# Half of the down product of a mixture-of-experts layer in three f16 passes, its result evacuated by ScalarE alone

## The chip, the cores and the metric

The kernel runs on one core of one Trainium2 chip. The metric is the device time of one execution in microseconds (us). An execution covers one whole step of the decoder: 1024 prompt tokens and 64 sample tokens, 1088 in all, padded to 1152 (9 blocks of 128).

## The reference, cut to what matters

One decoder layer: norm, projections, gated linear attention beside a causal convolution, output projection, residual; then a hierarchical mixture of experts; then a gated embedding and a final norm. All arrays are fp32. The part that the change touches is the mixture of experts, 4 groups of 8 experts, D_MODEL 1024, EXPERT_FF 256, two experts to each token:

```
for gi in range(N_GROUPS):
    hg = jax.nn.silu(jnp.einsum('nd,edf->nef', x, w_gate[gi])) * jnp.einsum('nd,edf->nef', x, w_up[gi])
    y = y + jnp.einsum('nef,efd->nd', hg * combine[:, gi, :, None], w_down[gi])
```

## The kernel before, in words

Up to about 528 us the kernel computes the attention, the convolution, the output projection and the routing. Then comes the expert stage, then (from about 907 us) the gated embedding with the final norm.

**The expert stage** works in tiles. Tile t holds up to 128 routed rows of one expert. The first NE = 32 tiles are one for each expert; experts with more than 128 rows get further ones, `count` of them, known only at run time (five in this case, so 37 tiles). Buffers are double, indexed by s = t % 2. For each tile:

- POOL gathers the rows of the normed input by index into `xg` (`gather`, L779) and later scatters the tile's result rows `yt` to DRAM `yrows` (`scatter`, L783). Both go through POOL's DMA queue. In `expert_io` (L786) the order is: wait for the transposes of tile t + 1, gather t + 3, wait for the result of tile t (`y_a` and `y_v`), scatter t. So the gather of tile t + 3 stands behind the scatter of tile t - 1.
- SP loads the weights: gate and up, 2 MB in two halves (`load_gu`, L597), of tile t + 4 once the two halves of the raw buffer have been split for t + 2 (`ws_lo`); down, 1 MB (`load_dn`, L603), of tile t + 2 once the down product of tile t is done (`y_ps`). In `expert_io` (L624) they stand in one queue, gate and up of t + 4, then down of t + 2.
- Gate and up weights are split into two f16 parts, a high and a low one, four quarters to a tile: ScalarE (ACT) copies fp32 to f16 (L1074), VectorE (DVE) subtracts that from the fp32 (L1574). The transposed rows are split in the same way (`xgT_out`, L1078 on ACT, L1578 on DVE). The product is then made of three f16 passes (high*high, high*low, low*high; `PASSES`, L1740).
- TensorE (PE) runs `expert(t, s)`: `gate_up(t)` (L2028, 24 f16 matmuls of 512 columns into bank 2 + s), `turn_xg(t + 1)` (L2015, 8 transposes), `down(t - 1)` (L2046) and `turn_h(t)` (L2035, 2 transposes into bank 5).
- `down` is two halves of 512 columns (banks 6 and 7), each 2 fp32 matmuls. It waits for `hT`, for the down weights and for the bank's last evacuation.
- ACT runs `silu(t)` (L1082), `xgT_out(t + 1)`, two quarters of the split of t + 2, `y_half(t - 1)` (L1088, bank 6), two more quarters. DVE runs `glu(t)` (L1602), `xgT_out(t + 1)`, two quarters, `hT_out(t)` (L1606, 256 columns of the transposed hidden values from PSUM to SBUF), `y_half(t - 1)` (L1612, bank 7), two quarters.

From tile 30 on other loops run. `expert_extra` handles the extra tiles; there `follow` puts the quarters of the next tile around `xgT_out`, on ACT all four ahead of `y_half`, on DVE two of them behind `hT_out`.

After the last tile PE tells `moe_done` and begins `project_p` (L2094). SP loads the weights of the embedding gate (L639) once the last `gate_up` is done; the results are read back (L667) once the last scatter has landed.

Of the kernel before, what the change touches and what calls it, by code (L numbers as in the profile page):

```python
# [8 lines left out]
F16 = mybir.dt.float16  # L9
I32 = mybir.dt.int32  # L10
ACT = mybir.ActivationFunctionType
# [3 lines left out]
P = 128  # L15
D = 1024
# [20 lines left out]
NE = G * E  # L37
FC = FF // P
# [89 lines left out]
def landed(t, s):  # L128

    return 8 * (t - s) + 16  # L130
# [7 lines left out]
def late(n, k):  # L138

    return not isinstance(n, int) or n >= k  # L140
# [13 lines left out]
def bass_decoder_step(nc, a, o):  # L154

    with ExitStack() as ctx:
        arena = ctx.enter_context(nc.sbuf_tensor("arena", [P, 40888], F32))
        psum = ctx.enter_context(nc.psum_tensor("psum", [P, 8, 512], F32))

        def at(start, *shape):  # L160

            n = int(np.prod(shape))
            v = arena[:, start:start + n]
            if len(shape) == 2:
                v = v.rearrange("p (a b) -> p a b", b=shape[1])
            elif len(shape) == 3:
                v = v.rearrange("p (a b c) -> p a b c", b=shape[1], c=shape[2])
            return v
# [7 lines left out]
        def sb(name, *shape, dt=F32, parts=P):  # L176
            return ctx.enter_context(nc.sbuf_tensor(name, [parts, *shape], dt))

        def sem(name):
            return ctx.enter_context(nc.semaphore(name))  # L180
# [67 lines left out]
        wdn = [at(w + KC * 2 * FF, FC, D) for w in (R3, R4)]  # L248
# [3 lines left out]
        yt = [at(RT + D * s, D) for s in range(2)]  # L252
        sil = [at(R3 + 8320 + FF * s, FF) for s in range(2)]
        hg = at(R3 + 8832, FF)
        hT = at(R4 + 7600, FC, P)
# [39 lines left out]
        qkT = sb("qkT", 2 * HP, P)  # L295
        PT = sb("PT", H, P)
        St = sb("St", HP, DV)
        Smid = sb("Smid", HP, 2 * DV)
# [2 lines left out]
        osq = sb("osq", 2, H)  # L301
        ostd = sb("ostd", 2, H)
        orst = sb("orst", 2, H)
        og = [at(RT + 2304, VW), v_sb[1][:]]
        wproj = [[th[:], qk[:]], [PT[:].rearrange("p a b -> p (a b)"), v_sb[0][:]]]
        pT = [*[side[1][:, PC * j:PC * (j + 1), :] for j in range(KC // PC)],
# [124 lines left out]
        dn_in = [sem(f"dn_in{s}") for s in range(2)]  # L431
# [9 lines left out]
        hT_rdy = sem("hT_rdy")  # L441
        y_ps = sem("y_ps")
        y_a = sem("y_a")
        y_v = sem("y_v")
        y_out = [sem(f"y_out{s}") for s in range(2)]
        y_all = sem("y_all")
        y_zero = sem("y_zero")
# [244 lines left out]
        def _(pl):  # L692
# [52 lines left out]
            for b in range(NB):  # L745
                x = pl.tensor_scalar(km[:, b, :], qk[:, QW:2 * QW], C["seqone"][:, b:b + 1], None, ALU.mult)
# [22 lines left out]
            for s in range(2):  # L769
                x = pl.memset(xg[s], 0.0)  # L770
# [15 lines left out]
            def expert_io(t, s):  # L786
                pl.wait_ge(xgT_ps, t + 2)
                gather(t + 3, 1 - s, ids[:, t + 3:t + 4])
                if t == 0:
                    pl.wait_ge(idy_rdy, 1)  # L790
                pl.wait_ge(y_a, t + 1)
                pl.wait_ge(y_v, t + 1)
                scatter(t, s, idy[:, t:t + 1])

            gather(0, 0, ids[:, 0:1])
# [8 lines left out]
            def scatter_extra(t, s):  # L804
                pl.wait_ge(y_out[s], landed(t, s) - 16)
                hold(pl, passed)
                pl.tensor_copy(idw[s][:], idy[:, bass.ds(t, 1)]).then_inc(idw_rdy, 1)
                pl.wait_ge(idw_rdy, t - NE + 2)
                pl.wait_ge(y_a, t + 1)
                pl.wait_ge(y_v, t + 1)  # L810
                hold(pl, passed)
                scatter(t, s, idw[s][:])

            with pl.If(count == 0):
                pl.wait_ge(y_a, NE)
                pl.wait_ge(y_v, NE)
                scatter(NE - 1, 1, idy[:, NE - 1:NE])

            def expert_extra(t, s):
# [18 lines left out]
        def _(act):  # L838
# [231 lines left out]
            def split_gu(t, s, q):  # L1070
                if q % (QS // 2) == 0:
                    act.wait_ge(gu_in[s][q // (QS // 2)], landed(t, s))
                part = slice(QK * q, QK * (q + 1))
                act.activation(wsp[s][0][:, part], wgu[s][:, part], ACT.Copy).then_inc(ws_hi, 1)  # L1074
# [9 lines left out]
            def y_half(t, s):  # L1084
                act.wait_ge(y_ps, t + 1)
                if late(t, 2):
                    act.wait_ge(y_out[s], 8 * (t - s))
                act.activation(yt[s][:, 0:512], psum[:, 6, :], ACT.Copy).then_inc(y_a, 1)  # L1088

            def expert(t, s):  # L1090
                silu(t, s)
                xgT_out(t + 1, 1 - s)
                split_gu(t + 2, s, 0)
                split_gu(t + 2, s, 1)
                if late(t, 1):
                    y_half(t - 1, 1 - s)
                split_gu(t + 2, s, 2)
                split_gu(t + 2, s, 3)

# [13 lines left out]
            silu(NE - 2, 0)  # L1113
            xgT_out(NE - 1, 1)
            y_half(NE - 3, 1)
            act.wait_ge(pos_rdy, 1)
            count = act.value_load(plan[0:1, EXTRA + 2:EXTRA + 3], min_val=0, max_val=EXTRA)
            silu(NE - 1, 1)
            with act.If(count > 0):
                follow(NE, 0)  # L1120
            y_half(NE - 2, 0)
            with act.If(count == 0):
                y_half(NE - 1, 1)

            def expert_extra(t, s):
                silu(t + NE, s)
                with act.If(count > t + 1):
                    follow(t + NE + 1, 1 - s)
                y_half(t + NE - 1, 1 - s)
                with act.If(count == t + 1):  # L1130
                    y_half(t + NE, s)

# [78 lines left out]
        def _(dve):  # L1211
# [213 lines left out]
            for b in range(NB):  # L1425
                dve.wait_ge(SU_ps, b + 1)
                for m, side_rows in SIDES:
                    x = dve.tensor_tensor(s0[side_rows, b], psum[side_rows, 5 + b % 3, :]  # L1428
                                          .rearrange("q (p m v) -> q p m v", m=2, v=DV)[:, :, m, :], s0[side_rows, b], ALU.add)
# [94 lines left out]
            for m in range(2):  # L1524
                x = dve.tensor_tensor(M12[:, m].rearrange("p n (g e) -> p n g e", e=E), over(ohg, E),
                                      oh[m].unsqueeze(2).to_broadcast([P, NT, G, E]), ALU.mult)
# [30 lines left out]
            for m in range(2):  # L1557
                t = slice(m * NT, (m + 1) * NT)
# [42 lines left out]
                dve.wait_ge(sil_rdy, t + 1)  # L1601
                dve.tensor_tensor(hg, sil[s], psum[:, 2 + s, FF:2 * FF], ALU.mult).then_inc(hg_rdy, 1)  # L1602

            def hT_out(t):
                dve.wait_ge(hT_ps, t + 1)
                dve.tensor_copy(hT, psum[:, 5, 0:FF].rearrange("p (a b) -> p a b", b=P)).then_inc(hT_rdy, 1)  # L1606

            def y_half(t, s):
                dve.wait_ge(y_ps, t + 1)
                if late(t, 2):  # L1610
                    dve.wait_ge(y_out[s], 8 * (t - s))
                dve.tensor_copy(yt[s][:, 512:D], psum[:, 7, :]).then_inc(y_v, 1)  # L1612

            def expert(t, s):
                glu(t, s)
                xgT_out(t + 1, 1 - s)
                split_gu(t + 2, s, 0)
                split_gu(t + 2, s, 1)
                hT_out(t)
                if late(t, 1):  # L1620
                    y_half(t - 1, 1 - s)
                split_gu(t + 2, s, 2)
                split_gu(t + 2, s, 3)

# [5 lines left out]
            experts(dve, expert)  # L1630
            glu(NE - 2, 0)
            xgT_out(NE - 1, 1)
            hT_out(NE - 2)
            y_half(NE - 3, 1)
            dve.wait_ge(pos_rdy, 1)
            count = dve.value_load(plan[0:1, EXTRA + 2:EXTRA + 3], min_val=0, max_val=EXTRA)
            glu(NE - 1, 1)
            with dve.If(count > 0):
                follow(NE, 0)
                hT_out(NE - 1)  # L1640
                split_gu(NE, 0, 2)
                split_gu(NE, 0, 3)
                y_half(NE - 2, 0)
            with dve.If(count == 0):
                hT_out(NE - 1)
                y_half(NE - 2, 0)
                y_half(NE - 1, 1)

            def expert_extra(t, s):
                glu(t + NE, s)  # L1650
                with dve.If(count > t + 1):
                    follow(t + NE + 1, 1 - s)
                    hT_out(t + NE)
                    split_gu(t + NE + 1, 1 - s, 2)
                    split_gu(t + NE + 1, 1 - s, 3)
                    y_half(t + NE - 1, 1 - s)
                with dve.If(count == t + 1):
                    hT_out(t + NE)
                    y_half(t + NE - 1, 1 - s)
                    y_half(t + NE, s)  # L1660

            extra(dve, count, expert_extra)

# [74 lines left out]
        def _(pe):  # L1738
            ident = C["ident"]
            PASSES = [(0, 0), (0, 1), (1, 0)]  # L1740
# [24 lines left out]
            for part in range(2):  # L1765
                for q in range(2):
                    x = conv_part(0, 0, part, range(4 * q, 4 * q + 4))
# [5 lines left out]
            for part in range(2):  # L1773
                for q in range(2):
                    x = conv_part(0, 1, part, range(4 * q, 4 * q + 4))
# [143 lines left out]
            for part, src in enumerate([cT, csq]):  # L1919
                for c in range(CC):  # L1920
                    for b in range(NBLK):
                        if part and b == 0:
                            pe.wait_ge(csq_rdy, c + 1)
                        x = pe.matmul(psum[:, 3 * part + b, 0:BLK], C["ones"], src[:, c, b * BLK:(b + 1) * BLK],
                                      start=c == 0, stop=c == CC - 1)
# [110 lines left out]
                x.then_inc(hT_ps, 1)  # L2036

            def down(t, s):
                pe.wait_ge(hT_rdy, t + 1)
                pe.wait_ge(dn_in[s], landed(t, s))  # L2040
                if late(t, 1):
                    pe.wait_ge(y_a, t)
                    pe.wait_ge(y_v, t)
                for half in range(2):
                    for k in range(FC):
                        x = pe.matmul(psum[:, 6 + half, :], hT[:, k, :], wdn[s][:, k, half * 512:(half + 1) * 512],  # L2046
                                      start=k == 0, stop=k == FC - 1)
                x.then_inc(y_ps, 1)

            def expert(t, s):  # L2050
# [133 lines left out]
```

## Time and profile before

| | |
|---|---|
| median of 3 runs | 1051.69 us (1049.58 to 1054.59) |
| the profiled execution's own time | 1051.49 us |
| its span in the profile | 1049.7 us |
| mean granted clock of TensorE over the span | 0.961 of full speed |
| PE busy | 959.9 us, 91% |
| DVE busy | 720.1 us, 69% |
| ACT busy | 493.8 us, 47% |
| POOL busy | 207.7 us, 20% |
| bytes moved by DMA | 191.11 MB, mean 182 GB/s |

Busy shares are means over the span. PE's matmuls are pipelined and their ends are modelled, so a PE at 100% in a stretch says that it always had a matmul under way. The chain of work that ended last tells in each stretch what set the pace; its pieces add up without overlap. A waiting transfer is seen in the time from its issue to its landing.

### The profile page before, as it was taken

Reading aid. Unit: us, or ns where it says so; the run is one execution under the profiler, and the core shown is the slowest. Engines: PE = TensorE matmul, PEld = TensorE weight load, DVE = VectorE, ACT = ScalarE, POOL = GpSimd, SP = SyncE. Lnnn points to the kernel's source line nnn. Section 1 sums busy time; section 2 is a strip of 40 time slices with the busy share of each in tenths; the row PEclk is TensorE's granted clock in tenths of the full one; section 3 lists DMA queues with packets and bytes.
Section 4 is the critical chain, followed back from the end, with each engine's and each line's share of the span. In section 5 each row is a group of like instructions: output and inputs, shape, how many; then the busy total and the mean of one; then the engine's idle time right before and its main releaser. Section 6 shows DMA issues by size and latency. Waiting matters only on the chain.

```text
span 1049.7 us, 14296 instructions
## 1 busy us (share of the span) xinstructions
PE 959.9 (91%) x4824; PEld 526.0 (50%) x4824; DVE 720.1 (69%) x873; ACT 493.8 (47%) x783; POOL 207.7 (20%) x210
## 2 busy tenths in 40 slices
PE   3999899999998589998159999999999999999996
PEld 2766455555555445555125455555444455445442
DVE  6689977877764954443777777776776756467773
ACT  5533044344444433331425565565565555456774
POOL 2000234665004221110021212212212223100000
PEclk9999899999999699999569999999999999999998
DMA  7245320000007123224668999999999978722421
GB/s 279 100 149 153 16 7 1 1 0 0 0 1 226 41 70 116 76 74 183 247 229 327 393 354 360 343 371 370 375 363 364 356 291 321 255 89 77 162 82 60
DMA packets 57017, 191.11 MB, mean 182 GB/s; under 512 B 19713, under 2 KB 25490, under 8 KB 42258
## 3 DMA queue, kind: packets, MB, share of 16 engines
q1 hardware_dynamic: 46034, 172.76, 46.7%
q0 software_dynamic: 10944, 17.85, 4.6%
q8 instruction: 22, 0.36, 0.1%
q14 instruction: 17, 0.14, 0.0%
HBM read 181.50 MB, written 31.09 MB: 203 GB/s over the span
## 4 chain that ended last, share of the span: by engine, by line
PE 72%; DMA 12%; DVE 7%; issue 4%; ACT 3%; POOL 1%; SPq 0%; DVEq 0%; POOLq 0%; ACTq 0%
PE psum L1796 14%; PE psum L2028 11%; DMA arena<-xn,ids 9%; PE psum L2104 9%; PE psum L1942 9%; PE psum L1756 9%; PE psum L2046 6%; PE psum L2015 3%; PE psum L2094 2%; PE psum L1984 1%; DVE arena L1574 1%; DMA arena<-in_x 1%; ACT arena L1078 1%; DMA arena<-in_w_ple 1%; POOL yrows L783 1%
## 5 line engine op out<-in xcount | busy, mean ns | idle before, releaser
L2028 PE MATMUL psum<-arena 128*128 128x512 f16 x888 | 199.0, 381 | 4.4 <-DVE arena L1578 4.4
L1574 DVE TENSOR_TENSOR arena<-arena 128x1024 f16<-128x1024 f32 x148 | 174.2, 1217 | 2.9 <-ACT arena L1074 2.9
L1260 DVE SCALAR_TENSOR_TENSOR arena<-arena,wc (+1 forms) x120 | 161.4, 1345 | 10.4 <-DVE arena L1260 8.7
L1796 PE MATMUL psum<-arena 128*128 128x512 f16 (+1 forms) x864 | 152.0, 330 | 4.0 <-issue 4.0
L1074 ACT ACTIVATE arena<-arena 128x1024 f16<-128x1024 f32 x148 | 147.1, 1048 | 0.1
L2028 PEld LDWEIGHTS psum<-arena 128*128 128x128 f16 x888 | 87.1, 98 | 102.4 <-DVE arena L1578 5.0
L2046 PE MATMUL psum<-arena 128*128 128x512 f32 x296 | 133.2, 593 | 1.2 <-DVE arena L1612 1.2
L1796 PEld LDWEIGHTS psum<-arena 128*128 (+1 forms) x864 | 68.6, 98 | 80.2 <-issue 10.0
L1942 PE MATMUL psum<-arena 128*128 128x512 f16 x432 | 98.3, 385 | 1.2 <-DVE arena L1428 1.2
L2104 PE MATMUL psum<-arena 128*128 128x512 f16 x432 | 94.7, 379 | 0.0
L1756 PE MATMUL psum<-arena 128*128 128x384 f16 (+1 forms) x576 | 91.5, 322 | 0.8 <-DVE arena L1226 0.8
L783 POOL DMA_INDIRECT yrows<-arena,idy x31 | 35.0, 1130 | 237.7 <-DVE arena L1612 230.1
L2046 PEld LDWEIGHTS psum<-arena 128*128 128x128 f32 x296 | 53.4, 190 | 54.6 <-issue 54.5
L1756 PEld LDWEIGHTS psum<-arena 128*128 128x128 f16 x576 | 57.0, 99 | 33.8 <-issue 3.0
L1578 DVE TENSOR_TENSOR arena<-psum,arena 128x1024 f16<-128x1024 f32 x37 | 45.3, 1223 | 41.8 <-ACT arena L1078 41.8
L1082 ACT ACTIVATE arena<-psum 128x256 f32<-128x256 f32 x37 | 14.2, 385 | 118.4 <-PE psum L2028 118.4
L1942 PEld LDWEIGHTS psum<-arena 128*128 128x128 f16 x432 | 43.0, 101 | 50.3 <-issue 2.8
L2104 PEld LDWEIGHTS psum<-arena 128*128 128x128 f16 x432 | 42.3, 98 | 49.5 <-issue 0.6
L2015 PE MATMUL psum<-cst,arena 128*128 128x128 f32 x368 | 49.1, 277 | 10.6 <-DMA arena<-xn,ids 10.5
L1602 DVE TENSOR_TENSOR arena<-arena,psum 128x256 f32<-128x256 f32 x37 | 15.6, 421 | 60.9 <-ACT arena L1082 60.9
L1078 ACT ACTIVATE arena<-psum 128x1024 f16<-128x1024 f32 x37 | 37.8, 1023 | 38.5 <-PE psum L2015 38.5
L2015 PEld LDWEIGHTS psum<-cst,arena 128*128 128x128 f32 x368 | 43.0, 143 | 22.4 <-DMA arena<-xn,ids 15.1
(280 smaller groups left out, 1182.7 us busy)
## 6 DMA issues: line engine op xcount, KB each, us to landing
arena<-in_w_gu SPq DMA_DIRECT2D x74, 1024.0 KB, 8.8
arena<-in_w_dn SPq DMA_DIRECT2D x37, 1024.0 KB, 7.0
arena<-yrows SPq DMA_DIRECT2D x18, 512.0 KB, 4.7
side<-in_w_tok SPq DMA_DIRECT2D x16, 388.0 KB, 3.6
arena<-in_x SPq DMA_DIRECT2D x9, 512.0 KB, 4.4
side<-in_x SPq DMA_DIRECT2D x9, 512.0 KB, 4.0
xn<-arena SPq DMA_DIRECT2D x9, 512.0 KB, 2.8
out_y<-arena SPq DMA_DIRECT2D x9, 512.0 KB, 3.0
```

Source lines behind the costliest of these rows:

```text
L783: pl.indirect_dma_start(a["yrows"], bass.IndirectOffsetOnAxis(rows_of, 0), yt[s], None, bounds_check=2 * TOK - 1, oob_is_err=False).then_i ...
L1074: act.activation(wsp[s][0][:, part], wgu[s][:, part], ACT.Copy).then_inc(ws_hi, 1)
L1078: act.activation(xgT[s][0], psum[:, 0:2, :].rearrange("p a (b c) -> p (a b) c", c=P), ACT.Copy).then_inc(xgT_a, 1)
L1260: dve.scalar_tensor_tensor(acc, src, w[:, k:k + 1], acc, ALU.mult, ALU.add).then_inc(conv, 1)
L1574: dve.tensor_tensor(wsp[s][1][:, part], wgu[s][:, part], wsp[s][0][:, part], ALU.subtract).then_inc(ws_lo, 1)
L1756: x = pe.matmul(psum[:, 2 * b + part, 0:WIDE[b]], wcv[c % 2][w][:, k, col:col + P], xnT[m][:, k, b * BLK:b * BLK + WIDE[b]], start=k + w + ...
L1796: x = pe.matmul(out, xnT[w][:, k, bass.ds(n * P, P)], wtok[m][:, k, col:col + width], start=k + w + m == 0, stop=k == KC - 1 and w == 1)
L1942: x = pe.matmul(psum[:, 2 * j + half, :], catT[j][w][:, k, :], wout[m][:, k, half * 512:(half + 1) * 512], start=k + w + m == 0, stop=k == ...
L2015: x = pe.transpose(psum[:, k // 4, (k % 4) * P:(k % 4 + 1) * P], src[:, k * P:(k + 1) * P], ident)
L2028: x = pe.matmul(psum[:, 2 + s, :], xgT[s][w][:, k, :], wsp[s][m][:, k, :], start=k + w + m == 0, stop=k == KC - 1 and w == 1)
L2046: x = pe.matmul(psum[:, 6 + half, :], hT[:, k, :], wdn[s][:, k, half * 512:(half + 1) * 512], start=k == 0, stop=k == FC - 1)
L2104: x = pe.matmul(psum[:, 2 + 4 * j + half, :], x3T[j][w][:, k, :], wgate[k][m][:, 0, half * 512:(half + 1) * 512], start=k + w + m == 0, st ...
```

## The change

The first 512 columns of the down product are made like the gate and up product: the down weights of these columns and the transposed hidden values `hT` are split into a high and a low f16 part, and PE runs three f16 passes (6 matmuls of 512 columns) in place of 2 fp32 ones. The other 512 columns stay in fp32 (2 matmuls). ACT makes the two high parts (new `split_dn`), after `y_half(t - 1)` in its order and ahead of the last two quarters; DVE makes the two low parts inside `hT_out`, ahead of its last two quarters. DVE's `y_half` and the semaphore `y_v` are gone; ACT evacuates both banks with one instruction of 1024 columns. The split parts have one buffer each, in space of `qkT`, `Smid` and `St`, which the attention no longer needs. `split_dn(t)` waits for the down weights of tile t (`dn_in`), for the down product of tile t - 1 (`y_ps`) and, for `hT`, for DVE's copy. The last tile's `split_dn` stands between two `y_half`.

```diff
+        f16_halves = [x[:].rearrange("p a b -> p (a b)").bitcast(F16).rearrange("p (a b) -> p a b", a=FC) for x in (qkT, Smid)]
+        hT16 = [St[:].rearrange("p a b -> p (a b)")[:, P * m:P * (m + 1)].bitcast(F16).rearrange("p (a b) -> p a b", a=FC)
+                for m in range(2)]
...
                 pl.wait_ge(y_a, t + 1)
-                pl.wait_ge(y_v, t + 1)
                 scatter(t, s, idy[:, t:t + 1])
...
-                act.activation(yt[s][:, 0:512], psum[:, 6, :], ACT.Copy).then_inc(y_a, 1)
+                act.activation(yt[s].rearrange("p (a b) -> p a b", b=512), psum[:, 6:8, :], ACT.Copy).then_inc(y_a, 1)
+
+            def split_dn(t, s):
+                act.wait_ge(dn_in[s], landed(t, s))
+                if late(t, 1):
+                    act.wait_ge(y_ps, t)
+                act.activation(f16_halves[0], wdn[s][:, :, 0:512], ACT.Copy).then_inc(dn_hi, 1)
+                act.wait_ge(hT_rdy, 3 * t + 1)
+                act.activation(hT16[0], hT, ACT.Copy).then_inc(dn_hi, 1)
...
                 if late(t, 1):
                     y_half(t - 1, 1 - s)
+                split_dn(t, s)
                 split_gu(t + 2, s, 2)
                 split_gu(t + 2, s, 3)
...
             y_half(NE - 2, 0)
+            split_dn(NE - 1, 1)
...
                 y_half(t + NE - 1, 1 - s)
+                split_dn(t + NE, s)
                 with act.If(count == t + 1):
                     y_half(t + NE, s)
...
-            def hT_out(t):
+            def hT_out(t, s):
                 dve.wait_ge(hT_ps, t + 1)
                 dve.tensor_copy(hT, psum[:, 5, 0:FF].rearrange("p (a b) -> p a b", b=P)).then_inc(hT_rdy, 1)
-
-            def y_half(t, s):
-                dve.wait_ge(y_ps, t + 1)
-                if late(t, 2):
-                    dve.wait_ge(y_out[s], 8 * (t - s))
-                dve.tensor_copy(yt[s][:, 512:D], psum[:, 7, :]).then_inc(y_v, 1)
+                dve.wait_ge(dn_hi, 2 * t + 1)
+                dve.tensor_tensor(f16_halves[1], wdn[s][:, :, 0:512], f16_halves[0], ALU.subtract).then_inc(hT_rdy, 1)
+                dve.wait_ge(dn_hi, 2 * t + 2)
+                dve.tensor_tensor(hT16[1], hT, hT16[0], ALU.subtract).then_inc(hT_rdy, 1)
...
-                pe.wait_ge(hT_rdy, t + 1)
+                pe.wait_ge(hT_rdy, 3 * t + 3)
                 pe.wait_ge(dn_in[s], landed(t, s))
                 if late(t, 1):
                     pe.wait_ge(y_a, t)
-                    pe.wait_ge(y_v, t)
-                for half in range(2):
-                    for k in range(FC):
-                        x = pe.matmul(psum[:, 6 + half, :], hT[:, k, :], wdn[s][:, k, half * 512:(half + 1) * 512],
-                                      start=k == 0, stop=k == FC - 1)
+                for k in range(FC):
+                    for w, m in PASSES:
+                        pe.matmul(psum[:, 6, :], hT16[w][:, k, :], f16_halves[m][:, k, :], start=k + w + m == 0,
+                                  stop=k == FC - 1 and w == 1)
+                for k in range(FC):
+                    x = pe.matmul(psum[:, 7, :], hT[:, k, :], wdn[s][:, k, 512:D], start=k == 0, stop=k == FC - 1)
                 x.then_inc(y_ps, 1)
```

## Rows read from the trace of the kernel before

**Rows 1.** Stretches of the expert stage: busy us, granted clock, DMA share, GB/s.

```profile
core 0: us, PE busy (x) PEld busy (x) DVE busy (x) ACT busy (x) POOL busy (x), PEclk, DMA share, GB/s
...
560.00:602.00 42.00, 41.40 (x180) 20.57 (x179) 30.57 (x35) 24.03 (x29) 9.25 (x9) 1.00 0.98 381
604.27:711.27 107.00, 107.00 (x464) 54.62 (x465) 78.05 (x88) 63.27 (x76) 24.22 (x22) 1.00 0.96 358
711.27:830.88 119.61, 117.58 (x504) 58.66 (x502) 85.34 (x96) 69.63 (x85) 25.59 (x25) 1.00 0.96 365
830.88:899.00 68.12, 68.12 (x295) 34.83 (x296) 45.40 (x52) 35.55 (x45) 16.47 (x21) 1.00 0.81 298
```

**Rows 2.** Chain that ended last, one middle tile: start us, us, what.

```profile
644.19 3.44 PE psum L2046 x8
647.84 5.18 PE psum L2028 x24
653.02 0.87 PE psum L2015 x8
```

**Rows 3.** The same chain, two late tiles.

```profile
731.13 1.11 PE psum L2015 x8
...
737.14 0.61 DVE arena L1612
...
738.64 1.11 POOL yrows L783
...
740.06 10.99 DMA arena<-xn,ids
751.10 1.11 PE psum L2015 x8
```

**Rows 4.** Groups by line and shape, 540 to 860 us: busy, mean ns | idle before.

```profile
L2028 PE MATMUL psum<-arena 128*128 128x512 f16 x790 | 176.8, 380 | 1.9 <-DVE arena L1578 1.9
L1574 DVE TENSOR_TENSOR arena<-arena 128x1024 f16<-128x1024 f32 x128 | 150.4, 1216 | 0.5 <-ACT arena L1074 0.5
L1074 ACT ACTIVATE arena<-arena 128x1024 f16<-128x1024 f32 x124 | 123.5, 1048 | 0.0
...
L1612 DVE COPY arena<-psum 128x512 f32<-128x512 f32 x31 | 21.1, 680 | 0.0
L1088 ACT ACTIVATE arena<-psum 128x512 f32<-128x512 f32 x31 | 18.5, 597 | 19.8 <-PE psum L2046 19.8
L1602 DVE TENSOR_TENSOR arena<-arena,psum 128x256 f32<-128x256 f32 x32 | 13.5, 421 | 50.8 <-ACT arena L1082 50.8
...
L1082 ACT ACTIVATE arena<-psum 128x256 f32<-128x256 f32 x32 | 12.3, 385 | 97.9 <-PE psum L2028 97.9
```

**Rows 5.** DMA issues with the median us to landing, 640 to 650 us.

```profile
arena<-in_w_dn SPq DMA_DIRECT2D x1, 1024.0 KB, 5.7
arena<-xn,ids POOLq DMA_INDIRECT x1, 7.5
```

**Rows 6.** The same view, 780 to 790 us.

```profile
arena<-in_w_dn SPq DMA_DIRECT2D x1, 1024.0 KB, 8.5
arena<-xn,ids POOLq DMA_INDIRECT x2, 11.0
```

**Rows 7.** Timeline of one tile: start us, us, engine, line, operation.

```profile
706.04 0.35 SPq L603 DMA_DIRECT2D arena<-in_w_dn  x1
706.48 1.99 ACT L1074 ACTIVATE arena<-arena 128x1024 f16<-128x1024 f32 x2
...
707.20 3.53 SPq L597 DMA_DIRECT2D arena<-in_w_gu  x2
...
707.87 2.35 DVE L1574 TENSOR_TENSOR arena<-arena 128x1024 f16<-128x1024 f32 x2
```

**Rows 8.** Timeline of the end of the expert stage and what follows.

```profile
903.91 3.67 PE L2046 MATMUL psum<-arena 128*128 128x512 f32 x8 [1.20 <-DVE arena L1612]
...
911.66 2.00 ACT L1173 ACTIVATE arena<-arena 128x1024 f16<-128x1024 f32 x2 [0.42 <-DMA arena<-in_w_ple]
...
914.62 1.12 PE L2094 MATMUL psum<-th,side 128*128 128x512 f32 x2 [0.18 <-ACT arena L1179]
...
919.16 1.02 ACT L1179 ACTIVATE arena<-psum 128x1024 f32<-128x1024 f32 x1
```

More of the change, by code:

```diff
@@ L443, in bass_decoder_step @@
         y_a = sem("y_a")
-        y_v = sem("y_v")
+        dn_hi = sem("dn_hi")
         y_out = [sem(f"y_out{s}") for s in range(2)]
@@ L809, in scatter_extra @@
                 pl.wait_ge(y_a, t + 1)
-                pl.wait_ge(y_v, t + 1)
                 hold(pl, passed)
@@ L815, in _ @@
                 pl.wait_ge(y_a, NE)
-                pl.wait_ge(y_v, NE)
                 scatter(NE - 1, 1, idy[:, NE - 1:NE])
@@ L1115, in _ @@
             y_half(NE - 3, 1)
+            split_dn(NE - 2, 0)
             act.wait_ge(pos_rdy, 1)
@@ L1618, in expert @@
                 split_gu(t + 2, s, 1)
-                hT_out(t)
-                if late(t, 1):
-                    y_half(t - 1, 1 - s)
+                hT_out(t, s)
                 split_gu(t + 2, s, 2)
@@ L1632, in _ @@
             xgT_out(NE - 1, 1)
-            hT_out(NE - 2)
-            y_half(NE - 3, 1)
+            hT_out(NE - 2, 0)
             dve.wait_ge(pos_rdy, 1)
@@ L1639, in _ @@
                 follow(NE, 0)
-                hT_out(NE - 1)
+                hT_out(NE - 1, 1)
                 split_gu(NE, 0, 2)
                 split_gu(NE, 0, 3)
-                y_half(NE - 2, 0)
             with dve.If(count == 0):
-                hT_out(NE - 1)
-                y_half(NE - 2, 0)
-                y_half(NE - 1, 1)
+                hT_out(NE - 1, 1)
             def expert_extra(t, s):
@@ L1652, in expert_extra @@
                     follow(t + NE + 1, 1 - s)
-                    hT_out(t + NE)
+                    hT_out(t + NE, s)
                     split_gu(t + NE + 1, 1 - s, 2)
                     split_gu(t + NE + 1, 1 - s, 3)
-                    y_half(t + NE - 1, 1 - s)
                 with dve.If(count == t + 1):
-                    hT_out(t + NE)
-                    y_half(t + NE - 1, 1 - s)
-                    y_half(t + NE, s)
+                    hT_out(t + NE, s)
             extra(dve, count, expert_extra)
```

## The prediction, made before the changed kernel ran

> **What bounds the kernel now.** I read the stretches of the expert stage first. TensorE is at full granted clock throughout and busy in every stretch, with no gap at all from 604 to 711 us and from 831 to 899 us; ScalarE is busy for some 60% of the time and VectorE for some 73%. The 16 DMA engines are busy to 0.96 to 0.98 from 560 to 831 us, and only to 0.81 after that [rows 1]. So there are two candidates, and the share alone doesn't tell them apart. The chain that ended last does. In the middle stretch it runs on TensorE without a break: transposes 0.87, down product 3.44, two transposes with their lead 0.21, gate and up product 5.18, one tile in 9.70 us [rows 2]. That repeats 11 times from 604 to 711 us (107.0 / 11 = 9.73). In the late stretch the chain goes another way: transposes, the down product, its evacuation by VectorE, POOL's scatter, then the gather that stands behind it, 11 us in flight, then the transposes of a tile two further on [rows 3]. Two tiles take 751.10 - 731.13 = 19.97 us there, 9.98 each, against 19.4 if TensorE set the pace; 12 tiles from 711 to 831 us. From 560 to 604 us it is the same at some 10.1 us a tile, 4 tiles.
>
> The time to landing says why the gather is late: in the middle a gather takes 7.5 us and down weights 5.7 [rows 5], late it is 11.0 and 8.5 [rows 6]. The bytes of a tile differ with the number of its rows; where they are many the transfers queue. The late stretch is bounded by the DMA engines as much as by the ring through POOL.
>
> **The change part by part.**
>
> TensorE. An fp32 matmul of 512 columns costs 3.44 / 4 = 0.86 us, an f16 one 5.18 / 24 = 0.216 [rows 2]. Down becomes 2 x 0.86 + 6 x 0.216 = 3.02, which is 0.42 less; a tile on TensorE becomes 9.28 to 9.31. f16 and fp32 matmuls already follow one another twice in each tile with TensorE at 100% [rows 1], so I price the mixing at nothing.
>
> VectorE loses a copy of 512 columns (0.68) and gains a subtraction over 1024 elements (1.22, as the quarters) and one over 256 (0.42, as the gated product) [rows 4]: +0.96 on 0.73 x 9.73 = 7.1, so 8.1 of 9.3 us. ScalarE gains 1.02 - 0.60 for the wider evacuation [rows 4, 8], 1.05 and 0.39 for the two high parts [rows 4]: +1.86 on 5.75, so 7.6. Both still fit, if their waits do. I lay out one tile from S, the end of gate and up. ScalarE: silu 0.4, the rows' high part to 2.0, two quarters to 4.0, evacuation of the tile before (its product ends at S + 3.9) to 5.0, high part of the weights to 6.0. VectorE: gated product, the rows' low part to 3.3, two quarters to 5.6, copy of hT to 6.05, low part of the weights to 7.3 (it waits for nothing: the high part is there at 6.0), low part of hT 7.7, last quarters 10.05. The down product that needs them starts at S + 9.3 + 0.9 = 10.2: 2.5 us of slack. The next gated product is due at S + 9.7 and starts at 10.05; its own user, the transposes, comes at 13.2, and the next low part can't start before 11.3. So nothing on TensorE moves; VectorE has about 1 us left. If its added instructions were dearer by more than that, the stage would be VectorE's.
>
> SP's queue. The last two quarters end later: before, 707.87 + 2.35 = 710.2, which is 4.2 after the down weights were issued [rows 7]; now about 6.1 after. The second half of gate and up is issued that much later, but it is used some 15 us on. The down weights are now needed by ScalarE at 10.4 us after their issue instead of by TensorE at about 16 us; in the late stretch they land in 8.5 [rows 6]. No stall as long as that holds, and 1.9 us are left.
>
> POOL. The scatter waits for ScalarE alone, done 1.1 us after the product instead of 2.1 (L1612 ended at 737.75, the product at 731.13 + 1.11 + 3.44 = 735.7 [rows 2, 3]); with the shorter product the ring of two tiles falls by 1.0 + 0.4 = 1.4 us, from 19.97 to 18.6, no longer above 2 x 9.3. If the gather still took 11 us, the late stretch would be TensorE's. But the gather takes 11 us because transfers queue, and that the change doesn't cure: it issues them sooner. I bound it by the shares. A tile holds 0.96 x 9.73 = 9.34 us of DMA work in the middle, 0.96 x 9.97 = 9.57 late, 0.98 x 10.1 = 9.9 early; the highest share of any long stretch is 0.98 [rows 1]. At that share the floors are 9.53, 9.77 and 10.1.
>
> The sum, as a gain:
> - first gather after the start, up to 1.4 earlier: 0.7 (0 to 1.4).
> - early, 4 tiles: 0.2 in all (0 to 4 x 0.8 = 3.2).
> - middle, 11 tiles: at the DMA floor 0.20 each, at TensorE's 0.42. Its queue is mostly short [rows 5]: I take 0.27, 3.0 (2.2 to 4.6).
> - late, 12 tiles: at the floor 0.20 each, 2.4; at TensorE's pace 0.69, 8.2; nothing if 0.96 is already its limit. The queue is long [rows 6], so I stay near the low end: 2.0.
> - 2 tiles with a light DMA (0.81) at 0.42: 0.8.
> - 5 extra tiles. There all four quarters of ScalarE stand ahead of the evacuation, so VectorE gets the high part at about S + 7.0 and has 6.6 to 6.9 us of work from it to the next low part of the rows, done at S + 13.6 to 13.9, due at 9.28 + 0.87 + 3.02 + 0.22 = 13.4. Two tiles lengthen by 0.2 to 0.5, so 0.3 remains of 0.42: 1.5.
> - the end, a loss: the last tile's splits aren't hidden. Its down product started 1.4 us after the one before ended (the two transposes and a wait of 1.2 for hT [rows 8]); now evacuation 1.0, high part 1.0, low parts 1.6 and latencies, some 3.9. Less the two shorter products (0.84) TensorE is free 1.6 us later, at 909.0 against 907.4. It then needs 6.9 us for two blocks, and waited at 914.62 for ScalarE, which had begun at 911.66 with the gate's weights [rows 8]: it is 1.3 late. -1.3.
>
> Together 6.9 us. The profiled execution took 1051.49 (span 1049.7), 0.2 under the median of 1051.69, so the forecast is **1044.6**.
>
> **The rivals.**
>
> A: the DMA engines are the bound and take all of it. For it: shares of 0.96 and landings that grow while nothing else does [rows 1, 6]. Against: the early stretch moved 381 GB/s where middle and late moved 358 and 365. Early, middle and late stretches then give 0, and the rest 0.8 + 1.5 - 1.3 = 1.0, with some of the middle's light tiles 1 to 3: 1049.5. The Trainium skill (DMA: Bandwidth & Descriptors, Specifications) gives a limit of about 358 GB/s for the HBM traffic of one core; by that rule middle and late are at the limit already and this rival is the outcome. The trace passes that figure for 42 us on end, at 381, so I don't take it as a wall.
>
> B: the queue isn't the cause, only the late issue is. The shorter ring removes the 11 us waits and TensorE sets the pace everywhere: 1.4 + 3.2 + 4.6 + 8.2 + 0.8 + 2.1 - 1.3 = 19.0, so 1032.5. For it: DMA engines aren't full even when the gather is late; against: the DMA engines have 0.96 of their time taken at the slower pace of now.
>
> C, slower: the down weights land late. ScalarE stands in its own queue at the weights' wait, behind it the last quarters and the next silu, and VectorE behind its high part. From the issue: landing L, 1.1 high part, then on VectorE 1.2, 0.4, 2.35, 0.4, 1.2, latencies 0.2, up to the gate and up product two tiles on, which gives a tile of (L + 6.7) / 2. It decides from L = 11.9 for a loss against 9.3, and from L = 12.8 against 9.73. At 13.5 it is 10.1: 11 x 0.4 + 12 x 0.13 + 1.3 = 7 us, 1058.5. For it: weights are issued closer behind one another than before (3.2 us after the second half instead of 5.3). Against: 8.5 is what the late stretch shows now.
>
> **How the numbers follow.** Forecast 0.50 (its own range 1038 to 1048), A 0.24, B 0.12, C 0.14. A measurement of this kernel can tell about 0.5%, 5.3 us, so faster means under 1046.4. That is all of B and about 0.44 of the forecast's half: 0.56. Within: the rest of the forecast and A, 0.30. Slower: C, 0.14. Range 1034 to 1054: it leaves out half of B and most of C.
>
> **What would show it.** Right: down products of 3.0 us; 9.3 to 9.5 us a tile in the middle; no idle time of ScalarE for down weights; the scatter 1 us sooner after the product, yet still gathers of about 11 us in the late chain, at 9.7 to 9.9 a tile; DMA shares of 0.97 to 0.98; TensorE waiting some 4 us before the last down product. Wrong: 9.98 unchanged late and 9.7 in the middle (A), no gather in the chain (B), or ScalarE idle behind a transfer of down weights (C).

## The result and the profile after

The changed kernel took 1065.47 us (median of 4 runs, 1064.53 to 1067.81) against 1051.07 for the kernel before beside it: a ratio of 1.0135, 95% interval 1.0104 to 1.0167. It is slower by 14 us, where 7 us less were forecast, and lies outside the stated range.

The page gives busy times and shares of the span of 1066.0 us:

```profile
PE 959.7 (90%) x4898; PEld 526.1 (49%) x4898; DVE 751.9 (71%) x910; ACT 555.4 (52%) x857; POOL 215.2 (20%) x210
```

TensorE is as busy as before although it has less to do, and ScalarE and VectorE gained 62 and 32 us. That says little until it is cut into stretches (columns as in [rows 1]):

```profile
604.00:707.70 103.70, 103.70 (x490) 54.05 (x489) 89.82 (x101) 83.85 (x101) 25.14 (x22) 1.00 1.00 380
707.70:779.40 71.70, 70.68 (x334) 36.10 (x332) 58.97 (x67) 55.64 (x67) 18.58 (x16) 1.00 0.99 381
779.40:839.20 59.80, 57.29 (x265) 28.66 (x265) 45.65 (x54) 40.99 (x52) 14.35 (x12) 1.00 0.94 357
839.20:911.50 72.30, 56.95 (x222) 26.80 (x221) 40.40 (x45) 36.39 (x45) 15.44 (x20) 0.86 0.57 201
911.50:924.30 12.80, 9.10 (x24) 3.98 (x22) 2.41 (x4) 2.66 (x4) 1.32 (x2) 0.73 0.68 250
```

The first stretch is better than before: TensorE without a gap, the DMA engines at 1.00. The fourth, the extra tiles, is a different kernel: TensorE has work for 57 of 72 us, its granted clock is 0.86, and the DMA engines are little more than half used. Placed beside the kernel before, the transposes of tile 32 start at 839.20 against 850.35 us: 11.2 us gained up to there. Of these, 1.8 us lie ahead of the stage, where nothing was changed, and tiles 0 and 1 lost 2.9 us at a lower granted clock (run e0 below looks at that); tiles 2 to 31 alone gained 11.8. The last gate and up product ends at 911.51 against 899.07: five tiles lost 23.6 us. TensorE begins what follows the expert stage at 924.17 against 907.42: another 4.3 lost; the rest of the span is 141.8 against 142.2. The sum is -11.2 + 23.6 + 4.3 - 0.4 = 16.3, the difference of the spans.

The chain of the changed kernel in the middle (start us, us, what), which answers to [rows 2]:

```profile
657.38 0.87 PE psum L2016 x8
658.26 1.29 PE psum L2046 x6
659.55 1.72 PE psum L2049 x4
661.49 5.18 PE psum L2029 x24
666.67 0.87 PE psum L2016 x8
```

Six f16 passes (L2046) 1.29, two fp32 matmuls (L2049) 1.72, one tile in 9.29. From 602 to 707 us all tiles are like this.

An extra tile on the timeline (start us, us, engine, line, operation, in brackets the idle time before and what ended it):

```profile
873.20 2.75 PE L2029 MATMUL psum<-arena 128*128 128x512 f16 x12
...
873.86 0.42 DVE L1618 COPY arena<-psum 128x256 f32<-128x256 f32 x1
874.06 1.02 ACT L1088 ACTIVATE arena<-psum 128x1024 f32<-128x1024 f32 x1
...
874.97 1.06 ACT L1094 ACTIVATE qkT<-arena 128x1024 f16<-128x1024 f32 x1
...
876.06 1.23 DVE L1620 TENSOR_TENSOR Smid<-arena,qkT 128x1024 f16<-128x1024 f32 x1 [1.78 <-ACT qkT L1094]
...
877.20 0.42 DVE L1622 TENSOR_TENSOR St<-arena,St 128x256 f16<-128x256 f32 x1
877.54 2.35 DVE L1586 TENSOR_TENSOR arena<-arena 128x1024 f16<-128x1024 f32 x2
...
878.81 4.45 PE L2029 MATMUL psum<-arena 128*128 128x512 f16 x12 [2.86 <-DVE arena L1586]
```

TensorE does half of a gate and up product and stops. The other half needs the last two quarters of the weights of this very tile (L1586), and VectorE makes them after the low parts of the down split (L1620, L1622), for which it first waits for ScalarE's high part (L1094), which stands behind the evacuation (L1088). The third quarter was due at 873.2 + 2.6 = 875.8 and is done at 878.8. After the pause the 12 matmuls take 4.45 us instead of 2.75: the clock has fallen. The longest of the five pauses had the slowest 12 matmuls behind it:

```profile
849.69 5.30 PE L2029 MATMUL psum<-arena 128*128 128x512 f16 x12 [3.63 <-DVE arena L1586]
```

The same place in the kernel before:

```profile
874.30 5.34 PE L2028 MATMUL psum<-arena 128*128 128x512 f16 x24
...
874.74 0.42 DVE L1606 COPY arena<-psum 128x256 f32<-128x256 f32 x1
...
875.07 2.35 DVE L1574 TENSOR_TENSOR arena<-arena 128x1024 f16<-128x1024 f32 x2
```

Here the third quarter is done at 876.3 and due at 876.9. There were 0.6 us to spare, and the change put 3.3 us of waits and work ahead of it (copy to quarters 877.54 - 873.86 = 3.7 instead of 0.3). TensorE's waits from 839 us on (engine, line, waited for: us in total, times, longest us):

```profile
PE psum L2029 <- DVE arena L1586: 15.4, 5, 3.6
PE psum L2046 <- DVE St L1622: 3.7, 1, 3.7
```

and ScalarE's for the down weights, over the whole expert stage:

```profile
ACT qkT L1094 <- DMA arena<-in_w_dn: 19.4, 9, 3.6
```

Five waits of 3.1 us, one for each extra tile, make 15.4 of the 23.6 us. The five shorter down products save 2.1 us, so some 10 us remain (23.6 + 2.1 - 15.4). They are the lower clock: TensorE's busy time in this stretch is 57.0 us where the same work at full clock, 48.7 - 2.1, would be 46.6. The second line is the last tile's own down product. The third is the late down weights, rival C; that they were late while the loss happened elsewhere had to be tested.

### The profile page after: what moved, and what is told of

It reads as the page before. It is cut to its first block, busy times and chain, and to the rows that moved or that the text cites. A ratio compares the mean times of both kernels' runs of the same rounds, so it can differ in the third digit from the quotient of the medians.

```text
span 1066.0 us, 14638 instructions
## 1 busy us (share of the span) xinstructions
PE 959.7 (90%) x4898; PEld 526.1 (49%) x4898; DVE 751.9 (71%) x910; ACT 555.4 (52%) x857; POOL 215.2 (20%) x210
## 4 chain that ended last, share of the span: by engine, by line
PE 76%; DMA 9%; DVE 6%; ACT 5%; issue 3%; POOL 0%; DVEq 0%; SPq 0%; ACTq 0%; POOLq 0%
PE psum L1797 14%; PE psum L2029 14%; PE psum L2106 9%; PE psum L1943 9%; PE psum L1757 9%; PE psum L2049 4%; DMA arena<-in_w_dn 4%; PE psum L2046 3%; PE psum L2016 3%; PE psum L2096 3%; DMA arena<-xn,ids 3%; PE psum L1985 1%; DMA arena<-in_x 1%; ACT arena L1074 1%; ACT qkT L1094 1%
## 5 line engine op out<-in xcount | busy, mean ns | idle before, releaser
L2029 PE MATMUL psum<-arena 128*128 128x512 f16 x888 | 211.7, 397 | 21.1 <-DVE arena L1586 15.4
L1586 DVE TENSOR_TENSOR arena<-arena 128x1024 f16<-128x1024 f32 x148 | 174.2, 1217 | 2.6 <-ACT arena L1074 2.6
L1272 DVE SCALAR_TENSOR_TENSOR arena<-arena,wc (+1 forms) x120 | 161.0, 1341 | 10.4 <-DVE arena L1272 8.7
L1943 PE MATMUL psum<-arena 128*128 128x512 f16 x432 | 97.2, 382 | 1.2 <-DVE arena L1440 1.2
L2106 PE MATMUL psum<-arena 128*128 128x512 f16 x432 | 94.7, 379 | 0.0
L2049 PE MATMUL psum<-arena 128*128 128x512 f32 x148 | 71.0, 603 | 0.0
L1620 DVE TENSOR_TENSOR Smid<-arena,qkT 128x1024 f16<-128x1024 f32 x37 | 45.3, 1225 | 32.4 <-ACT qkT L1094 30.9
L782 POOL DMA_INDIRECT arena<-xn,ids x34 | 41.1, 1209 | 78.6 <-DVE ids L1579 54.9
L2046 PE MATMUL psum<-qkT,St 128*128 128x512 f16 x148 | 51.0, 386 | 4.9 <-DVE St L1622 4.8
L2016 PEld LDWEIGHTS psum<-cst,arena 128*128 128x128 f32 x368 | 44.3, 145 | 19.4 <-DMA arena<-xn,ids 10.8
```

Source lines behind the costliest of these rows:

```text
L1272: dve.scalar_tensor_tensor(acc, src, w[:, k:k + 1], acc, ALU.mult, ALU.add).then_inc(conv, 1)
L1586: dve.tensor_tensor(wsp[s][1][:, part], wgu[s][:, part], wsp[s][0][:, part], ALU.subtract).then_inc(ws_lo, 1)
L1620: dve.tensor_tensor(f16_halves[1], wdn[s][:, :, 0:512], f16_halves[0], ALU.subtract).then_inc(hT_rdy, 1)
L1943: x = pe.matmul(psum[:, 2 * j + half, :], catT[j][w][:, k, :], wout[m][:, k, half * 512:(half + 1) * 512], start=k + w + m == 0, stop=k == ...
L2016: x = pe.transpose(psum[:, k // 4, (k % 4) * P:(k % 4 + 1) * P], src[:, k * P:(k + 1) * P], ident)
L2029: x = pe.matmul(psum[:, 2 + s, :], xgT[s][w][:, k, :], wsp[s][m][:, k, :], start=k + w + m == 0, stop=k == KC - 1 and w == 1)
```

## The experiments

Three theories: Q, the order of VectorE in the extra tiles; L, late down weights; W, too much work on ScalarE and VectorE. Three kernels (e1, e2, e5) tell them apart, and e3 prices the wide evacuation.

**e1: the quarters first in tiles 31 to 36.** The same instructions in another order.

```diff
-                    hT_out(t + NE, s)
+                    hT_copy(t + NE)
                     split_gu(t + NE + 1, 1 - s, 2)
                     split_gu(t + NE + 1, 1 - s, 3)
+                    dn_lo(t + NE, s)
```

(`hT_copy` and `dn_lo` are the two parts of `hT_out`; the same for tile 31.)

> The changed kernel, but for tiles 31 to 36 VectorE makes the last two quarters of the next tile's gate and up split ahead of the two low parts of the down split; the same instructions, another order. Theory Q (the quarters of the next tile, which gate and up needs at once there, stood behind the low parts): the waits of 3 us in the middle of gate and up go, the granted clock stays at 1.00 in this stretch, an extra tile falls from 14.2 us to 9.3 to 9.8, the total to 1043 to 1047 us. Theory L (late down weights hold ScalarE and through it all the rest): extra tiles stay above 13 us and the total above 1060. Theory W (VectorE and ScalarE simply have too much to do): at most a third of the loss comes back, 1058 or more.

Measured: 1040.92 us, ratio to the kernel before 0.9917 (0.9892 to 0.9942). An extra tile in its timeline, and its stretch of extra tiles:

```profile
869.07 5.34 PE L2037 MATMUL psum<-arena 128*128 128x512 f16 x24
...
869.93 0.41 DVE L1622 COPY arena<-psum 128x256 f32<-128x256 f32 x1
...
870.27 2.35 DVE L1586 TENSOR_TENSOR arena<-arena 128x1024 f16<-128x1024 f32 x2
...
872.54 1.22 DVE L1626 TENSOR_TENSOR Smid<-arena,qkT 128x1024 f16<-128x1024 f32 x1
```

```profile
845.88:884.00 38.12, 37.83 (x179) 19.32 (x178) 31.96 (x36) 29.35 (x37) 11.68 (x17) 1.00 0.83 316
```

The quarters come at once, the low parts after them without a wait, gate and up runs through, the clock is 1.00, a tile takes 9.3 to 9.7 us. 24.6 us came back, and the time is 2 us below what Q had said (1043 to 1047). L and W are out as causes of the loss: the amount of work is the same and the down weights are still late (22.9 us of ScalarE's idle time).

**e2: no down split in tiles 31 to 36.**

```diff
-                split_dn(t + NE, s)
...
-                down(t + NE - 1, 1 - s)
+                down_plain(t + NE - 1, 1 - s)
```

(`down_plain` is the fp32 product of before; `hT_out` of these tiles is the copy alone.)

> The changed kernel, but tiles 31 to 36 use the fp32 down product as before, with no down split; ScalarE evacuates both banks everywhere. Theory Q: the first 31 tiles keep their gain of some 11 us, the extra ones take 9.7 us and the end is as in the kernel before: 1039 to 1043 us. Theory L: the late down weights come at tiles 27 to 31, which still have their split, and hold all that follows: 1055 or more.

Measured: 1037.54 us, ratio 0.9885 (0.9857 to 0.9913). Its stretch of late tiles and that of the extra ones:

```profile
776.70:836.40 59.70, 57.23 (x265) 28.61 (x264) 46.46 (x54) 41.83 (x53) 14.24 (x12) 1.00 0.94 360
845.69:884.00 38.31, 38.31 (x167) 19.54 (x166) 26.05 (x28) 23.96 (x28) 11.41 (x16) 1.00 0.81 304
```

This speaks against L once more: ScalarE still waits 19.3 us in all for down weights, and the kernel is 12.5 us faster than the one before. The late stretch is the same as in the changed kernel (59.7 and 59.8 us for six tiles); the kernel before took 59.1 for them, from 791.29 to 850.35. So with late weights these tiles gain nothing and lose 0.6 us. The result is also 1.5 us faster than said.

**e3: the wide evacuation alone**, on the kernel before: the edit of `y_half` on ACT, DVE's `y_half` and `y_v` gone, fp32 throughout.

> The kernel before with one edit: ScalarE evacuates both banks of the down product, VectorE none. No split, fp32 throughout. If the late gathers of the kernel before come from the late issue behind the scatter, the scatter 1 us sooner gives 0.2 to 0.3 us a tile in the early and late stretches: 1046 to 1048.5 us. If the DMA engines are at their limit there, nothing: 1050 to 1052.

Measured: 1046.15 us, ratio 0.9964 (0.9946 to 0.9982), at the fast end of what the first theory gives. TensorE's waits for gathers from 535 to 925 us, in the kernel before and then here:

```profile
PE psum L2015 <- DMA arena<-xn,ids: 3.2, 8, 0.6
```

```profile
PE psum L1997 <- DMA arena<-xn,ids: 1.6, 2, 1.5
```

(The first gather, ahead of 535 us, is waited for in both, 7.3 and 7.0 us.) One wait of 1.5, at tile 19, is nearly all that is left. Tiles 20 to 31 take 9.71 us, not 9.9 as there, with landings of gathers still at 10.5 to 11.2 us. So the ring through POOL was real: the scatter and the gather behind it came too late, and the DMA engines had room.

**e5: all splits, but TensorE in fp32.**

```diff
-                for k in range(FC):
-                    for w, m in PASSES:
-                        pe.matmul(psum[:, 6, :], hT16[w][:, k, :], f16_halves[m][:, k, :], ...
-                for k in range(FC):
-                    x = pe.matmul(psum[:, 7, :], hT[:, k, :], wdn[s][:, k, 512:D], ...
+                for half in range(2):
+                    for k in range(FC):
+                        x = pe.matmul(psum[:, 6 + half, :], hT[:, k, :], wdn[s][:, k, half * 512:(half + 1) * 512], ...
```

> The changed kernel with all of its splits, waits and their order, but TensorE makes both halves of the down product in fp32, so the split parts are not used. It measures what the three f16 passes give TensorE. All theories: 9.7 us instead of 9.28 in the first 25 tiles, so 4 to 11 us more than the changed kernel less what the DMA engines would have held back: 1069 to 1077 us. Theory L adds that at 9.7 us a tile the down weights are no longer late (landing under 10 us), so that ScalarE's idle time for them goes and the extra tiles improve too: under 1062.

Measured: 1072.84 us, ratio 1.0216 (1.0175 to 1.0256). Two stretches of it, most of the normal tiles and the extra ones, and TensorE's wait in the second:

```profile
700.00:836.12 136.12, 135.79 (x587) 68.85 (x586) 109.93 (x125) 104.03 (x126) 34.67 (x28) 1.00 0.98 371
845.83:914.00 68.17, 54.74 (x213) 25.79 (x212) 40.41 (x45) 36.60 (x46) 15.07 (x20) 0.92 0.60 213
```

```profile
PE psum L2029 <- DVE arena L1586: 13.4, 5, 2.8
```

The splits cost the normal tiles nothing: 9.71 us each, as in e3. W is out there too. ScalarE's idle time for down weights falls from 19.4 to 6.0 us, and the extra tiles still take 12.5 to 14.2: L expected them to improve, and they did not. The loss needs only the order of VectorE, not the f16 passes.

With the cause settled two questions were left: what the end of the stage costs, and why tiles 26 to 31 don't run at 9.3. One run looked at the kernel before again.

**e0: the kernel before, a second trace.**

> The kernel before, unchanged, for a second trace of it. Question: in the first trace its tile 1 took 8.60 us at the start of the stage, in the changed kernel and the four variants so far 10.29, with a lower granted clock. Theory P (the phase of the clock at the start of the stage, which differs from execution to execution and has nothing to do with the change): 8.6 or 10.3 here, either can come, and the time differs by up to 3 us from the first trace's 1051.5. Theory S (the new work at the start causes it): 8.6 again.

Measured: 1052.04 us. The start of the stage as one stretch (columns as in [rows 1]), in the first trace:

```profile
535.00:560.00 25.00, 20.56 (x91) 10.36 (x90) 17.52 (x23) 11.11 (x14) 1.98 (x2) 0.87 0.78 279
```

the same stretch in this second trace:

```profile
535.00:560.00 25.00, 20.56 (x82) 9.61 (x81) 16.30 (x21) 9.89 (x12) 1.98 (x2) 0.80 0.73 267
```

and in e7, which comes next:

```profile
535.00:560.00 25.00, 22.16 (x101) 10.80 (x102) 21.24 (x28) 14.06 (x17) 3.39 (x4) 0.92 0.78 272
```

The granted clock (last but two) is 0.87, 0.80 and 0.92, and tile 1 takes 8.60, 10.19 and 8.60 us. Two executions of the same kernel differ, and changed ones fall on either side: theory P, in that the change isn't needed for it. What decides between the two values is not shown. Single traces carry up to 2.9 us of this in tiles 0 and 1; the medians do not depend on one trace.

**e7: as e1, and the last tile's down product plain.**

```diff
-                split_dn(t + NE, s)
+                with act.If(count > t + 1):
+                    split_dn(t + NE, s)
...
                 with pe.If(count == t + 1):
-                    down(t + NE, s)
+                    down_plain(t + NE, s)
```

> As e1 (quarters first in tiles 31 to 36), and the last tile's down product is plain fp32 with no split. Theory: the chain evacuation, high part, low parts, down product at the end (TensorE stood 3.7 us and the clock fell) goes, 4 to 5 us less than e1 at the end: 1035.5 to 1037.5 us, and 1 to 2 under e2, whose extra tiles take 9.7 instead of 9.3. If the end is hidden behind the load of the gate weights after all: 1040 to 1042, as e1.

Measured: 1034.46 us, ratio 0.9847 (0.9818 to 0.9875), the fastest kernel that computes everything, 6.5 us under e1. From the end of the last gate and up product to the next stage it is 7.9 us against 12.9 in e1, so 5.0 of the 6.5 are the end. At the end of the stage the changed kernel shows

```profile
918.44 0.59 PE L2046 MATMUL psum<-qkT,St 128*128 128x512 f16 x1 [3.70 <-DVE St L1622]
...
920.95 3.38 PE L2049 MATMUL psum<-arena 128*128 128x512 f32 x4
...
924.17 1.02 PE L2096 MATMUL psum<-th,side 128*128 128x512 f32 x2
```

and e7

```profile
885.59 3.67 PE L2055 MATMUL psum<-arena 128*128 128x512 f32 x8 [1.07 <-ACT arena L1088]
...
889.09 1.02 PE L2116 MATMUL psum<-th,side 128*128 128x512 f32 x2
```

A wait of 3.70 us, after which the two fp32 matmuls take 3.38 us instead of 1.88, is replaced by one of 1.07, after which the eight take 3.67. The end was not hidden by the load of the gate weights.

**e8: the third quarter ahead of the down split** in normal tiles, on both engines; **e9: the down weights in two transfers**, the f16 columns first. Both on top of e7.

```diff
                 split_gu(t + 2, s, 2)
                 split_dn(t, s)
                 split_gu(t + 2, s, 3)
```

```diff
+                for c, done in enumerate([dn_in, dn_in2]):
+                    cols = slice(512 * c, 512 * (c + 1))
+                    sp.dma_start(wdn[s][:, :, cols], a["w_dn"][bass.ds(e, 1), :, :, cols].rearrange("a p k f -> (a p) k f")
+                                 ).then_inc(done[s], 16)
```

> As e7, but in tiles 0 to 29 the third quarter goes ahead of the down split on both engines, so ScalarE asks for the down weights some 1 us later. Question: tiles 26 to 30 take 10 to 10.6 us because ScalarE waits up to 3.5 us for down weights. Theory D (the wait's place costs: latency): each late tile gains up to 1 us, 2 to 4 us in all, 1032 to 1035. Theory F (the DMA engines are at their limit there, the wait is only where it shows): the same tiles still take 9.9 to 10.4 on the mean, the gain is under 1.5 us, 1035 to 1037. If VectorE is now the one that is late (its low parts end only just ahead of the down product): slower than e7.

> As e7, but the down weights come in two transfers of 512 KB, the f16 columns first. Theory D: the columns that ScalarE needs land 1 to 1.5 us sooner, the late tiles gain 1 to 3 us in all, 1033 to 1036. Theory F: no gain, since the same bytes have to come; and if pieces of 2 KB in a row instead of 4 make the DMA engines less efficient, the wait grows: 1036 to 1042.

Measured: e8 1037.84 us (0.9863, 0.9834 to 0.9892), e9 1038.08 (0.9876, 0.9851 to 0.9901). Neither gains on e7. D expected 1 to 4 us of gain and is not borne out: the late tiles still take 9.7 to 10.5 us in both. Both medians are over 3 us above e7; the intervals overlap, so a loss is not shown, but each is where its expectation had put one. In e8 TensorE waits 3.5 us for VectorE's low parts, in e7 1.5. In e9 the down pieces land no sooner than the whole did (800 to 810 us, e9, then e7):

```profile
arena<-in_w_dn SPq DMA_DIRECT2D x2, 512.0 KB, 14.1
```

```profile
arena<-in_w_dn SPq DMA_DIRECT2D x2, 1024.0 KB, 13.1
```

That spoke for F, too many bytes, which was then tried by itself.

**e10: fewer bytes.** From tile 2 on only the first half of the down weights' columns is loaded; the fp32 half of the product uses old data, so that part of the computation is left out.

```diff
+                cols = slice(0, 512 if late(t, 2) else D)
+                sp.dma_start(wdn[s][:, :, cols], a["w_dn"][bass.ds(e, 1), :, :, cols].rearrange("a p k f -> (a p) k f")
```

> As e7, but from tile 2 on only the first 512 columns of the down weights are loaded (512 KB in place of 1 MB, of some 3.6 MB a tile); the fp32 half of the product uses what lies in the buffer, so this part of the computation is left out. Question: why tiles 25 to 30 take 9.5 to 10.7 us in e7 although the place of the wait (e8) and the order of the bytes (e9) changed nothing. Theory F (too many bytes for the time of a tile): with a seventh fewer bytes no tile between 3 and 36 takes over 9.35, ScalarE has no idle time for down weights, gathers land in under 9 us, and the time falls by 5 to 7 us against e7, to 1027 to 1030. Theory D (the wait's latency in ScalarE's order): the weights still arrive late in part, under 3 us of gain. Theory H (something else in those tiles): they stay at 9.5 us or more with the transfers early.

Measured: 1030.62 us, ratio 0.9808 (0.9778 to 0.9838), 3.8 us under e7. The intervals of the two just overlap, but the slowest execution of e10 (1032.30) is faster than the fastest of e7 (1032.97), and tiles 26 to 31 are 4.3 us shorter in the trace. The late stretch of e7, then of e10:

```profile
775.00:835.00 60.00, 57.28 (x266) 28.68 (x265) 46.39 (x54) 42.06 (x53) 14.21 (x12) 1.00 0.93 359
```

```profile
775.00:835.00 60.00, 60.00 (x288) 31.73 (x287) 47.57 (x55) 44.31 (x55) 14.54 (x13) 1.00 0.91 314
```

From tile 2 on all tiles of e10 but one (9.96) take 9.28 to 9.35, and ScalarE doesn't wait for down weights any more: F holds for the pace. e10 also halves the very transfer that ScalarE waits for; that this alone is enough is what e9 speaks against, where the first half, sent by itself, still came late. The gain was somewhat less than said (5 to 7), and one part of F missed. Issues at 800 to 810 us with their time to landing, e7 (its down weights are shown above) and then e10:

```profile
arena<-xn,ids POOLq DMA_INDIRECT x1, 10.8
```

```profile
arena<-in_w_dn SPq DMA_DIRECT2D x1, 512.0 KB, 5.5
...
arena<-xn,ids POOLq DMA_INDIRECT x1, 10.4
```

The weights land in well under half the time, the gathers take as long as before (median 10.6 against 10.8 for those issued from 710 to 806 us; only the last three before 832 us land sooner, 6.5 against 9.3).

## Why the prediction was wrong

**The step that failed** is the term "5 extra tiles", +1.5. It laid out VectorE's order up to "the next low part of the rows" and took that as the only thing that is due. In the normal tiles that is enough: the quarters are for a tile two further on. One of them in the changed kernel:

```profile
664.87 2.35 DVE L1586 TENSOR_TENSOR arena<-arena 128x1024 f16<-128x1024 f32 x2
...
670.61 5.34 PE L2029 MATMUL psum<-arena 128*128 128x512 f16 x24
```

The third quarter is done at 666.05 and due at 670.6 + 2.6 = 673.2, 7 us later. In the extra tiles `follow` splits the weights of the next tile, whose gate and up product starts 0.4 us before the copy of hT (0.7 in the changed kernel) and needs the third quarter 2.6 us on. The prediction's own front part said that two of the quarters stand behind `hT_out` there; that the change puts a wait into `hT_out` was noted for the low parts' user and not for what is queued behind them. Instead of +1.5 the term is -23.6: 15.4 of waits and some 10 of a clock that fell behind them, less the 2.1 of the shorter products. e1 shows it by moving two instructions in each of these tiles, e5 by keeping the order and taking away the f16 passes.

**The end**, -1.3: its direction and mechanism were right, its size was not. Measured -3.9. The last down product started 3.9 us after the one before ended, as laid out, 3.7 of it a wait. But it was taken that this product runs at full clock; it took 5.9 us (to 924.33) instead of 3.0. e7 shows the size: without this chain the end is 5.0 us shorter than in e1.

**TensorE**, 3.02 for 3.44: exact, 9.28 to 9.29 a tile, nothing for mixing f16 and fp32. **VectorE and ScalarE** in normal tiles: exact within 0.02 us each (1.22, 0.42, 1.02, 1.05, and 0.41 for 0.39); they fit, and e5 shows that they cost nothing there.

**The middle and late stretches**, +3.0 and +2.0, with 0.2 early and 0.7 at the start: too low. With 0.8 for two light tiles 6.7 us were forecast up to tile 32; measured were 11.2, and 11.8 in tiles 2 to 31 alone (3.9 up to tile 7, 4.7 in tiles 8 to 18, 4.0 in 20 to 25, a loss of 0.7 in 26 to 31). The step was the floor: the highest share of a long stretch, 0.98, was taken as what the DMA engines can do at most. They ran at 1.00 for 100 us and moved 380 GB/s where [rows 1] has 358. The share of before said that they were asked for no more. Rival A falls with this. The Trainium skill (DMA: Bandwidth & Descriptors, Specifications) gives about 358 GB/s as the HBM limit of a core, half of a stack's 716. As a wall for the one core that runs here it doesn't hold: the measurement decides, and it is 380 over 104 us. Rival B is right for tiles 2 to 25 (9.28 to 9.59 us, but 10.32 at tile 19) and wrong for the late ones.

**POOL**: the scatter starts 1.0 us sooner after the product, as said, and e3 shows what that is worth alone, 3.9 us. But the late chain had been read with a gap in it. It does not pass through the down product; between the rows shown as [rows 3] it runs along VectorE's own queue:

```profile
734.46 1.51 DVE arena L1574 x2
...
736.72 0.42 DVE arena L1606
737.14 0.61 DVE arena L1612
```

The evacuation was late since it stood behind quarters and the copy of hT. Moving it to ScalarE is what shortened the ring; the 0.4 us of a shorter product, which the prediction added, could count only after that. "The gather takes 11 us because transfers queue" is not borne out as far as the weights' transfers go: with these landing in 5.5 us it takes 10.4 (e10). Why it does stays open.

**Rival C**, the late down weights: it happened, at tiles 26 to 31, with landings of 12 to 14 us where the forecast had carried over the 8.5 of the kernel before. Its parts add up to 6.85, not 6.7; (L + 6.85) / 2 gives 9.9 to 10.4 for L from 13 to 14. Measured were 9.6 to 10.9 a tile, 10.0 on the mean. It decided between the gain and none for six tiles, not between faster and slower. It was the rival on the slower side, and the slower result came from elsewhere.

What stays open: in late tiles the DMA engines' share falls to 0.94 while transfers take 13 us. Whether some of the 16 engines are full and others not was not tried.

## What to carry to other kernels

Where a change puts a wait in front of instructions of an engine, list what stands behind it for every loop in which the code runs, with the moment at which each is due: here the third quarter of the same split had 7 us to spare where it is made two tiles ahead and 0.6 where it is made one ahead, and in this kernel the tail and the data-dependent loop are where it is made one ahead. A pause of 3 us on TensorE can cost more than itself: behind each of the five here the matmuls ran at the lower clock for a while, 10 us in all on top of 15.4. A DMA share of 0.96 under an engine that sets the pace tells what was asked for, not what can be had.

## What the runs showed of the hardware

- The DMA engines' share reached 1.00 for a stretch of 104 us, with 380 GB/s.
- The granted clock fell after pauses of some 3 us: behind the five pauses of 3.63, 2.72, 2.86, 3.08 and 3.07 us in the extra tiles gate and up's second half took 5.30, 4.24, 4.45, 4.45 and 4.26 us instead of 2.75, and the mean granted clock was 0.86 over them. Pauses of up to 1.1 us in late tiles left it at 1.00. The Trainium skill (TensorE: Matmul & The Clock Gate, Part 1: The HAM clock gate) says that the clock is either at 2.4 or at 1.2 GHz. By that rule 12 matmuls, 2.6 us of TensorE's time at the higher one, would take an estimated 5.2 us wholly at the lower one; the first of the five, 5.30, agrees, and the others lie in between.
- Gathers by index issued from 710 to 806 us take a median of 10.8 us to landing beside down weights that land in 12.3 us (e7), and 10.6 beside half as large ones that land in 6.0 (e10).
- At the start of the stage the granted clock differs between executions of one kernel: 0.87 or 0.80 from 535 to 560 us, 8.60 or 10.19 us for the same tile.
